# The last mixer: softmax weights straight behind the maximum, scans and rotary products behind them

## What was changed

On VectorE, a block's weights (`c_weights`) are now issued straight behind its maximum (and a few small steps of some blocks), and the rotary product or scan of that step behind the weights. On ScalarE, the copies of units 5 and 8 (`m_evac`) come ahead of a table load (and, at unit 5, of two exponentials of the decay), and the split of unit 9's step comes behind the first block's exponentials. No operation is added or left out.

```diff
             for n in range(20):
-                if n != 18:
+                if n not in (9, 18):
                     split(U_MI + n + 2)
...
                 if n == 5:
                     m_sigmoids(3)
-                    act.preload_act_table_set("natural_log_exp_and_others")
-                    m_decay(0, 0)
-                    m_decay(0, 1)
...
                     act.preload_act_table_set("sqrt_and_others")
                     m_sqrts(0)
                     m_sqrts(1)
-                    act.preload_act_table_set("natural_log_exp_and_others")
                 for k in range(KT):
...
                         if m < 16:
                             c_exps(m)
+                        if m == 0:
+                            split(U_MI + n + 2)
...
                 m_evac(n)
+                if n in (5, 8):
+                    act.preload_act_table_set("natural_log_exp_and_others")
+                if n == 5:
+                    m_decay(0, 0)
+                    m_decay(0, 1)
...
                             c_max(m)
                         if m == 15:
                             c_norm(2)
+                        if m in (9, 12, 16):
+                            c_low((9, 12, 16).index(m))
+                        if m == 14:
+                            m_both(3)
+                            m_gelu_cube(0)
+                        if m < 16:
+                            c_weights(m)
                         if m in (1, 4, 6, 9, 11):
                             m_rope(3 + (1, 4, 6, 9, 11).index(m))
                         if m in (0, 2, 3, 5):
                             m_scan(0, (0, 2, 3, 5).index(m))
                         if m in (7, 8, 10, 12):
                             m_scan(1, (7, 8, 10, 12).index(m))
-                        if m in (9, 12, 16):
-                            c_low((9, 12, 16).index(m))
                         if m == 13:
                             m_both(0)
                             m_both(1)
                             m_both(2)
-                        if m == 14:
-                            m_both(3)
-                            m_gelu_cube(0)
-                        if m < 16:
-                            c_weights(m)
```

## What the kernel has to compute

```python
z = h @ w_mix_in
q, k, v, xr, yr = split(z)
# attention, for each head and each block of 128 queries
s = einsum('bqhmd,bkhmd->bhmqk', rope(q) * HEAD_DIM ** -0.5, rope(k))
p = softmax(s, axis=-1)
w = p[:, :, 0] - lam * p[:, :, 1]
o = rms_norm(einsum('bhqk,bkhe->bqhe', w, v)) * (1 - lambda_init)
# recurrent group, forward and reverse
xc = conv4(xr)
r, i = sigmoid(gates(xc))
log_a = -8 * r * softplus(-lam)
a = exp(log_a)
b = sqrt(-expm1(2 * log_a)) * i * xc
h = scan(a, b)            # h[t] = a[t] * h[t-1] + b[t]
rec = (h_forward + h_reverse) * gelu(yr)
y = concatenate([o, rec]) @ w_mix_out
```

## Where the time went without the edit

| what | value |
|---|---|
| time, median of 3 | 2391.39 us (2390.26 to 2391.66) |
| profiled execution | 2392.65 us, span 2390.9 us |
| TensorE (PE) busy | 2343.0 us (98%) |
| VectorE (DVE) busy | 1438.4 us (60%) |
| ScalarE (ACT) busy | 1038.0 us (43%) |
| granted TensorE clock, mean | 0.998 |
| chain that ended last | PE 89%, DVE 6%, ACT 3%, issue 1% |

### Its profile

How to read it: one execution, slowest core, us unless ns; L and a number is a source line. 1 busy time by engine, 2 the same in 40 slices (tenths; PEclk the granted TensorE clock), 3 DMA queues, 4 the chain that set the end, 5 groups by cost and what they waited for, 6 DMA issues and landing times.

```text
span 2390.9 us, 30910 instructions
## 1 busy us (share of the span) xinstructions
PE 2343.0 (98%) x11342; PEld 1981.9 (83%) x11342; DVE 1438.4 (60%) x2073; ACT 1038.0 (43%) x1562; POOL 0.2 (0%) x4
## 2 busy tenths in 40 slices
PE   7999999999999999999999999999999998999999
PEld 5788888888888886888888878888867676888887
DVE  7877777767556567867556664323366985433333
ACT  5655555544223247854223333223347565332333
POOL 0000000000000000000000000000000000000000
PEclk9999999999999999999999999999999999999999
DMA  4222222234444531024544523333322112223232
GB/s 155 80 80 79 79 79 79 80 102 172 155 155 157 176 106 62 1 89 151 176 140 158 176 81 109 106 97 106 106 62 79 52 46 71 91 95 114 90 113 71
DMA packets 71246, 249.57 MB, mean 104 GB/s; under 512 B 9824, under 2 KB 10336, under 8 KB 70752
## 3 DMA queue, kind: packets, MB, share of 16 engines
q1 hardware_dynamic: 68912, 247.28, 30.8%
q10 hardware_dynamic: 2224, 0.79, 0.1%
HBM read 245.94 MB, written 2.10 MB: 104 GB/s over the span
## 4 chain that ended last, share of the span: by engine, by line
PE 89%; DVE 6%; ACT 3%; issue 1%; DMA 0%; SPq 0%; ACTq 0%; DVEq 0%
PE psum L438 27%; PE psum L439 26%; PE psum L440 26%; PE psum L502 2%; PE psum L886 1%; PE psum L533 1%; DVE w_lo L1734 1%; PE psum L562 1%; PE psum L555 1%; PE psum L940 1%; DVE nrm L1711 1%; DVE x L2248 0%; PE psum L538 0%; DVE y L2246 0%; PE psum L990 0%
## 5 line engine op out<-in xcount | busy, mean ns | idle before, releaser
L438 PE MATMUL psum<-h_hi,w_hi 128*128 128x512 f32 x1768 | 683.6, 387 | 9.4 <-DVE w_lo L1734 4.5
L439 PE MATMUL psum<-h_lo,w_hi 128*128 128x512 f32 x1768 | 670.8, 379 | 0.0
L440 PE MATMUL psum<-h_hi,w_lo 128*128 128x512 f32 x1768 | 670.8, 379 | 0.0
L1070 ACT ACTIVATE w_hi<-raw 128x1024 fp32r<-128x1024 f32 x385 | 403.1, 1052 | 465.6 <-PE psum L440 456.1
L1734 DVE TENSOR_TENSOR w_lo<-raw,w_hi 128x1024 fp32r<-128x1024 f32 x385 | 465.8, 1219 | 137.1 <-ACT w_hi L1070 135.7
L438 PEld LDWEIGHTS psum<-h_hi,w_hi 128*128 128x128 f32 x1768 | 334.6, 189 | 69.6 <-issue 10.7
L440 PEld LDWEIGHTS psum<-h_hi,w_lo 128*128 128x128 f32 x1768 | 334.6, 189 | 47.5
L439 PEld LDWEIGHTS psum<-h_lo,w_hi 128*128 128x128 f32 x1768 | 334.6, 189 | 47.4 <-issue 2.6
L2226 DVE TENSOR_TENSOR s_s<-s_g,psum 128x512 f32<-128x512 f32 x44 | 30.2, 687 | 281.9 <-issue 223.9
L438 PE MATMUL psum<-f_hi,w_hi 128*128 128x512 f32 x512 | 194.0, 379 | 0.0
L439 PE MATMUL psum<-f_lo,w_hi 128*128 128x512 f32 x512 | 194.0, 379 | 0.0
(11 more groups left out here) (343 smaller groups left out, 3252.0 us busy)
## 6 DMA issues: line engine op xcount, KB each, us to landing
raw<-stream SPq DMA_DIRECT2D x385, 512.0 KB, 3.5
ada_raw<-ada_in SPq DMA_DIRECT2D x72, 512.0 KB, 4.1
x<-x_in SPq DMA_DIRECT2D x2, 1024.0 KB, 6.5
out<-x SPq DMA_DIRECT2D x8, 256.0 KB, 2.4
a_mask<-mask_in SPq DMA_DIRECT2D x1, 1024.0 KB, 9.7
crow<-crow_in SPq DMA_DIRECT2D x2, 512.0 KB, 5.0
gatew<-gate_in ACTq DMA_DIRECT2D x2, 256.0 KB, 3.7
a_cos<-rope_in SPq DMA_DIRECT2D x1, 256.0 KB, 7.9
```

Of the source, the lines that this page charges most:

```text
L438: nc.tensor.matmul(o, whi, xh, start=start, stop=False)
L439: nc.tensor.matmul(o, whi, xl, start=False, stop=False)
L440: return nc.tensor.matmul(o, wlo, xh, start=False, stop=stop)
L1070: A(w_hi[:, slot(u0), :], raw[:, slot(u0), :], ACT.Copy).then_inc(S["hi"], 1)
```

## Timing with the edit

Change in run time: +0.91%.

| | before | after |
|---|---|---|
| time, median of 7 | 2391.39 us | 2413.68 us |
| ratio, 95% interval | | 1.0091 (1.0079 to 1.0102) |
| span of the traced execution | 2390.9 us | 2410.2 us |
| granted TensorE clock, mean | 0.998 | 0.997 |

The changed kernel is slower by about 0.9%, some 21 to 22 us. Two of its seven executions ran with a lowered clock throughout, so the ratio leaves them out (the median of the other five is 2412.05 us), and the trace read here is that of a repeat of the same kernel (2412.04 us).

What follows compares the result with a forecast made beforehand. VectorE was to set the pace in the last mixer: 18.9 us of new idleness, about 7.6 us absorbed, makes 11.3 us; less about 1.5 us of gain, about 10 us slower. Forecast 2401 us, between 2395.5 and 2406.

Steps and rivals of the forecast that it cites:

- its direction: Whole kernel: slower by over 0.2% at chance 0.83, within 0.2% at 0.13, faster by over 0.2% at 0.04.
- 7.6 us of idle time: VectorE's idle time in the last mixer: 1.0 and 4.1 us, plus about a third of 7.5 us, expected to absorb waits.
- 13 gaps of 1.45 us: Attention blocks 0 to 12, with a scan or rotary product: VectorE idles through ScalarE's exponentials, 18.9 us in all.
- 11.3 us: Last mixer: gets this much longer, from 18.9 us of new VectorE idleness against about 7.6 us that can absorb it.
- TensorE wait for weights in nearly every block: Last mixer's attention blocks: VectorE sets the pace and TensorE waits for its weights; the mixer gets 11.3 us longer.
- The gain of about 2 us: Last mixer: nearly 1 us from a copy passing a table load, about 1 us from the first block's earlier exponentials.
- 4.9 us of TensorE's waits: Last mixer: 2.2 us for weights, 1.9 us for projection tiles, 0.8 us for exponentials; about half expected back.

## Review

### Why the prediction was right in its cause and wrong in its size

**The main cause.** VectorE works in order, and with a block's weights straight behind its maximum it has nothing to do while ScalarE makes the exponentials. In the trace of the changed kernel it waited 25.9 us for exponentials in the attention blocks, where it had waited 4.0 us, and the blocks took 124.1 us in place of 102.3. Through the first seven blocks the chain that ended last lay on VectorE and ScalarE alone. With VectorE's part of the change alone the kernel took 2413.82 us. With the whole change, but the two products ahead of a scan or of a rotary sum put back between maximum and weights, it took 2390.80 us, the time of before. VectorE still waited 9.4 us for exponentials in that run, and its other idle time shrank (from 9.3 to 3.5 us) by about as much as this wait had grown: that much fits into the slack, and 25.9 us does not. The forecast had this cause, and its direction. The Trainium skill, page "PSUM — Partial Sum Buffer", section "Engine vs sequencer instructions", says that the queues of ScalarE and VectorE are strictly first in, first out; the trace agrees, with 1.51 us of idle time in front of the weights of most blocks, a time in which the scan's two products ran without a wait once they were put back ahead.

**What failed: that 7.6 us of idle time would absorb the new waits.** The forecast set 13 gaps of 1.45 us, 18.9 us, against 7.6 us of idle time that VectorE had already, and got 11.3 us, about 10 less the gain. Measured, the waits for exponentials grew by 21.9 us (25.9 - 4.0), 3.0 more than the forecast's gaps. But VectorE's other idle time only went from 9.3 us (13.3 - 4.0) to 7.2 us (33.1 - 25.9). So 2.1 us were absorbed and not 7.6, the greatest of the errors, and VectorE's idle time grew by 19.9 us (33.1 - 13.3). With 1.9 us more of busy time in the stretch that makes the 21.8 us by which the blocks grew.

**Why it was not absorbed.** The forecast had TensorE wait for weights in nearly every block. It waited for them for 1.6 us in all, in four; its long stops came from elsewhere, since the forecast did not follow the other operations that moved. The rotary products moved behind the weights too, and TensorE uses the PSUM bank that they read: at blocks 7, 10 and 12 it stood 4.06, 1.77 and 3.81 us in front of a sum or a transposition until the product had been read, with that block's scores behind it in order. Then VectorE in turn waited for the scores, 4.8 us in three blocks, and for exponentials that came late, 2.3 us and not 1.5. So the engine that sets the pace waited for one that it had held up itself, and its idle time was no reserve. With the three TensorE operations put three weight tiles later the kernel took 2407.16 us, about 5 us less than the changed kernel's 2412 to 2414, VectorE's wait for scores fell to 1.0 us, and its other idle time to 3.5 us. So without this coupling 5.8 us were absorbed (9.3 - 3.5), not far from the forecast's 7.6. One of the three stops stayed, since block 12's scores need the last rotary result itself; how much of the roughly 16 us that were left is this stop and how much the gaps, no run shows.

**The clock was not in the sum.** The 499 matmuls of the blocks were busy for 105.7 us in place of 98.2, since the granted clock fell behind each long stop. As a term of the total it is small: with matmuls on constants in four of the stops the clock stayed at 1.00 in the blocks, these took 2.7 us less, and the kernel took 2411.04 us, 1 to 3 us less. At one stop the added matmuls ran over by about 1 us, and the clock fell behind the blocks in that run, so a few us more may belong to it; that stays open. The rest, as far as the traces show, hides behind VectorE, which was late anyway.

**The gain of about 2 us did not come.** The forecast expected about half of 4.9 us of TensorE's waits back from ScalarE's copies ahead of table loads and the first block's exponentials ahead of a split, and put 1.5 us into its sum. With ScalarE's part of the change alone the kernel took 2391.46 us, a ratio of 1.0000 (0.9991 to 1.0010): TensorE's waits for tiles and first exponentials fell from 2.7 to 1.3 us, and those for weights and a rotary product rose from 2.2 to 3.8 us. The blocks do not begin clearly earlier either: at 1851.0, 1851.4 and 1851.8 us in three traces with the change, at 1851.7 before. A likely reason, which no run tests by itself, is that an earlier copy does not help when the engine behind it, VectorE, is nearly full: it was busy for 89.1 of 102.3 us in the blocks before.

### What to carry to other kernels

On an engine that works in order, what stands between an operation and another engine's answer is no delay of the answer's consumer but the work that covers the round trip; before it is moved away, compare its length with the round trip, and the engine's idle time in that stretch (not over the whole span) with the sum of the gaps. Idle time that comes from waiting for another engine is no sure reserve if that engine will wait for the one that gets later: here 5.8 us of it could be used without that coupling, and 2.1 us with it. And for each operation that moves along, look up every reader of its results and every next user of its buffers.

### What the runs showed of the hardware that had not been expected

Four single stops of TensorE, of 2.31 to 4.06 us, were each followed by a lower granted clock: 0.57 in the 4 us behind the longest, at block 7, 0.61 behind that of 3.81 us at block 12, and 0.61 and 0.74 behind those of 2.31 and 2.58 us. Behind one of 1.77 us it stayed at 1.00. The four matmuls of a block's scores took 1.90 us of the chain behind the longest stop, where 1.06 us was usual. The Trainium skill, page "TensorE: Matmul & The Clock Gate", section "HAM oscillation — how this bites in real kernels", tells of a kernel whose waits for transfers between bursts of matmuls made the clock fall to half, so that the next burst started slow; the trace agrees that stops do this, but in this kernel the slow matmuls were mostly hidden by the engine that set the pace (7.6 us of busy time more, against 2.7 us in the blocks when the clock was kept up). The length of a stop does not decide it alone: in the kernel with TensorE's sums put later, the clock stayed at 1.00 behind a stop of 2.60 us before a rotation, and was 0.77 in the 4 us around the end of one of 2.58 us and 0.81 in the next 4.
